# Second norm of a decoder trunk: scaled on VectorE in one pass, transposed by DMA

**Profile.** One profiled execution on the slowest core, in us unless ns is written; L12 is line 12 of the kernel. 1 busy time (PEld: TensorE's weight loads), 2 busy tenths in 40 slices (PEclk: granted clock), 3 DMA queues, 4 the chain that ended last, 5 costly groups with the idle time before them and its releaser, 6 DMA issues.

```text
span 2794.9 us, 41615 instructions; the slowest of 8 cores (2788.0 to 2794.9 us)
## 1 busy us (share of the span) xinstructions
PE 2696.2 (96%) x14838; PEld 1350.3 (48%) x14838; DVE 1188.7 (43%) x1929; ACT 777.0 (28%) x1304; POOL 563.6 (20%) x688
## 2 busy tenths in 40 slices
PE   3889999999999999999989999999999999999998
PEld 2455444444566544444445554444445654444443
DVE  4546332414536623233464662322344473324146
ACT  3426642010433510101253441011023362010103
POOL 3505300000420800000152270000023153000001
PEclk7989999999999999999999999999999999999999
DMA  8647435230043562321363464222103371232202
GB/s 217 118 108 136 77 76 84 32 44 16 4 94 91 88 83 38 41 41 19 91 180 99 97 87 61 41 38 38 16 16 57 101 111 24 31 50 34 38 16 121
DMA packets 236731, 192.31 MB, mean 69 GB/s; under 512 B 79800, under 2 KB 194036, under 8 KB 236276
## 3 DMA queue, kind: packets, MB, share of 16 engines
q0 software_dynamic: 134144, 94.91, 24.4%
q1 hardware_dynamic: 99252, 88.45, 11.2%
q10 hardware_dynamic: 3136, 6.29, 0.7%
HBM read 233.89 MB, written 30.93 MB: 95 GB/s over the span
## 4 chain that ended last, share of the span: by engine, by line
PE 92%; DMA 2%; issue 2%; POOL 1%; SPq 1%; ACT 1%; DVE 1%; POOLq 0%; ACTq 0%; DVEq 0%
PE bank L312 77%; PE bank L459 8%; PE bank L383 2%; PE bank L322 2%; PE bank L403 2%; PE bank L404 2%; SPq L299 1%; DMA wlF<-conv_w 1%; DMA pbuf<-yst 0%; DMA out<-ost 0%; POOL rsd L1078 0%; PE bank L443 0%; PE bank L497 0%; DMA toe_scratch<-stg 0%; POOL hb L1096 0%
## 5 line engine op out<-in xcount | busy, mean ns | idle before, releaser
L312 PE MATMUL bank<-hT,ring 128*128 128x512 bf16 x5632 | 1226.7, 379 | 0.0
L312 PEld LDWEIGHTS bank<-hT,ring 128*128 128x128 bf16 x5632 | 549.6, 98 | 656.5
L794 DVE TENSOR_TENSOR act<-t,bank 128x512 bf16<-128x512 f32 x352 | 242.0, 688 | 931.0 <-PE bank L312 903.1
L312 PE MATMUL bank<-wd,act 128*128 128x512 bf16 x2816 | 620.7, 380 | 3.7 <-DVE act L794 3.7
L677 DVE TENSOR_TENSOR x_sb<-x_sb,bank 128x512 f32<-128x512 f32 x640 | 437.2, 687 | 319.8 <-PE bank L312 250.3
L1052 ACT ACTIVATE t<-bank 128x512 f32<-128x512 f32 x352 | 209.3, 595 | 1299.7 <-PE bank L312 1299.4
L312 PEld LDWEIGHTS bank<-wd,act 128*128 128x128 bf16 x2816 | 276.0, 98 | 337.3 <-issue 7.3
L1140 POOL DMA_DIRECT2D ring<-w_gate_up x88 | 77.6, 891 | 809.6 <-PE bank L312 729.4
L459 PE MATMUL bank<-w_out_sb,hT 128*128 128x512 bf16 x1024 | 230.2, 379 | 0.0
L1096 POOL TENSOR_SCALAR hb<-x_sb,rsd 128x1024 bf16<-128x1024 f32 x70 | 201.1, 2873 | 12.6 <-POOL rsd L1078 11.2
L312 PE MATMUL bank<-w_ag,hT 128*128 128x384 bf16 x1024 | 176.2, 329 | 2.4 <-DVE yst L580 1.6
(11 more groups left out here) (129 smaller groups left out, 1583.1 us busy)
## 6 DMA issues: line engine op xcount, KB each, us to landing
ring<-w_gate_up POOLq DMA_DIRECT2D x88, 512.0 KB, 7.7
toe<-toe_scratch SPq DMA_DIRECT2D x96, 256.0 KB, 2.8
wd<-w_down POOLq DMA_DIRECT2D x12, 1536.0 KB, 12.3
x_sb<-x SPq DMA_DIRECT2D x32, 512.0 KB, 11.8
out<-ost SPq DMA_DIRECT2D x32, 512.0 KB, 2.9
w_ag<-w_in POOLq DMA_DIRECT2D x8, 768.0 KB, 20.1
toe_scratch<-stg ACTq DMA_DIRECT2D x4, 1536.0 KB, 12.4
w_uvz<-w_in POOLq DMA_DIRECT2D x8, 768.0 KB, 13.3
```

The source lines that it names most:

```text
L312: ins = e.matmul(out, a, b, start=(n == 0), stop=(n == len(pairs) - 1))
L794: e.tensor_tensor(out=act[:, f - f0, j * NT:(j + 1) * NT], in0=tt_[n % 2][:], in1=bank[BK("up", s, l, f, j)][:], op=ALU.mult).then_inc(BK. ...
```

**Starting point.**

| | us |
|---|---|
| time, median of 3 runs (lowest, highest) | 2810.75 (2799.1, 3036.61) |
| time of the profiled execution | 2796.55 |
| span of its slowest core (core 4; all: 2788.0 to 2794.9) | 2794.9 |
| TensorE busy | 2696.2 (96%) |
| VectorE busy | 1188.7 (43%) |
| ScalarE busy | 777.0 (28%) |
| GpSimd busy | 563.6 (20%) |
| TensorE's share of the chain that ended last | 92% |
| mean granted TensorE clock, by core | 0.982 to 0.985 |

**Computes.**

```python
def rms_norm(x, g):
    xf = x.astype(jnp.float32)
    y = xf * lax.rsqrt(jnp.mean(xf * xf, axis=-1, keepdims=True) + RMS_EPS)
    return (y * g.astype(jnp.float32)).astype(x.dtype)

def reference(x, ...):          # x: (16, 2048, 1024) float32, DEPTH = 2, D_FF = 2816
    for l in range(DEPTH):
        h = rms_norm(x, norm1_g[l])
        z = h @ w_in[l]
        ...                     # three token mixers: ya, yb, yc
        x = x + jnp.concatenate([ya, yb, yc], axis=-1) @ w_out[l]
        h = rms_norm(x, norm2_g[l])                    # the second norm
        gate, up = jnp.split(h @ w_gate_up[l], 2, axis=-1)
        x = x + (jax.nn.silu(gate) * up) @ w_down[l]
    return rms_norm(x, final_g)
```

**Modification.** VectorE computes x * rstd * norm2_g of a chunk in one `scalar_tensor_tensor` into hb (`hb_g`), with norm2_g spread over 128 partitions in a new tile gB. A DMA with transposition, issued from ScalarE's queue (`h_move`), writes hb into hT. The transposes on TensorE, their evictions and the scaling on GpSimd and ScalarE go. gB lies at the end of the region of wd and is loaded by GpSimd's queue where wd's first piece was; that piece is now loaded after the last `hb_g`. A square's scratch output is the chunk's own hb buffer, so it waits for the move of four chunks earlier.

```diff
+    gB = alloc("gB", [128, D], F32, rD(8192))
...
+    d_g = Count(nc, "dma_g", values, 16)
+    d_h = [Count(nc, "dma_h%d" % i, values, 16) for i in range(4)]
...
             if f == 0:
-                e.wait_ge(dv_.sem, dv_.at("bank", "T", (2, s, l), 4 * j + 3))
+                for q in range(4):
+                    e.wait_ge(d_h[q].sem, d_h[q].at(s, l, j))
...
-                if tc >= 3:
-                    norm_tr(t2, tc - 3)
...
+        def hb_g(s, l, tc):
+            tag = (2, s, l)
+            if tc == 0:
+                e.wait_ge(d_g.sem, d_g.at(s, l))
+            if tc >= 4:
+                e.wait_ge(d_h[tc % 4].sem, d_h[tc % 4].at(s, l, tc // 4 - 1))
+            e.wait_ge(gp_.sem, gp_.at("rstd", tag, tc))
+            e.scalar_tensor_tensor(out=hb_of(tag, tc)[:], in0=x[:, tc, :], scalar=rsd[:, 2, tc:tc + 1], in1=gB[:],
+                                   op0=ALU.mult, op1=ALU.mult).then_inc(dv_.up("hb", tag, tc), 1)
...
-                if tc >= 3:
-                    norm_put(t2, tc - 3)
+                if tc >= 2:
+                    hb_g(s, l, tc - 2)
+            hb_g(s, l, 14)
+            hb_g(s, l, 15)
...
+            elif tag[0] == 2:
+                rest = hb_of(tag, tc)[:]
+                if tc >= 4:
+                    e.wait_ge(d_h[tc % 4].sem, d_h[tc % 4].at(tag[1], tag[2], tc // 4 - 1))
...
+        def h_move(s, l, tc):
+            j, q = tc // 4, tc % 4
+            e.wait_ge(dv_.sem, dv_.at("hb", (2, s, l), tc))
+            e.dma_start(out=hT[:, j, :, q * 128:(q + 1) * 128], in_=hb_of((2, s, l), tc)[:],
+                        transpose=True).then_inc(d_h[q].up(s, l, j), 16)
...
                 square(t2, tc)
-                if tc > 0 and hb_on_act(t2, tc - 1):
-                    hb_act(t2, tc - 1)
+                if tc >= 3:
+                    h_move(s, l, tc - 3)
...
-            hb_act(t2, 15)
+            for tc in range(13, NTC - 1):
+                h_move(s, l, tc)
...
+                    if n == 1:
+                        h_move(s, l, NTC - 1)
...
             e.wait_ge(dv_.sem, dv_.at("yb", s, l, NJ - 1, 2))
-            load_wd(s, l, 0)
+            e.dma_start(out=gB[:], in_=norm2_g_d[l].partition_broadcast(128)).then_inc(d_g.up(s, l), 16)
             t2 = (2, s, l)
             for tc in range(NTC):
-                hb_scale(t2, tc)
+                rstd(t2, tc)
...
+            e.wait_ge(dv_.sem, dv_.at("hb", t2, NTC - 1))
+            load_wd(s, l, 0)
```

More of the change, by code:

```diff
@@ L539, in tensor_engine @@
                             gate_up(s, l, f, j)
[L540 to L544, removed]
                     for tc in range(NTC):
@@ L797, in vector_engine @@
                     n += 1
[L798 to L802, removed]
                     if ci == LASTC:
```

**After the run.** Run time went up by 2.4%.

The change makes the kernel slower: the ratio to the kernel before is 1.0242, 95% interval 1.0159 to 1.0326, at 2868.3, 2868.5 and 2881.95 us. Each of these comparisons is between executions in which no die ran at a lower clock than the other; others took up to some 500 us more, with either kernel, and are left out. The interval reaches across 2%, so that it is slower is shown, and by how much over or under 2% is not.

The account below looks back on a forecast made before the run. The prediction took TensorE to bound the kernel where the change acts. With gB's wait and ScalarE's circle, the last move came 32 us later per pass, 128 in four, on a base of 2800: 2930 us, range 2820 to 3100.

Parts of the forecast that it names:

- gB behind the ring loads: Second norm's first scaling: gB, queued behind the ring loads, lands at about 938; VectorE stands from about 918, freeing no banks.
- The circle of square, move and next square: On ScalarE, each square waits for an earlier move to leave its buffer: period likely 5.5 us against TensorE's 3.5.
- The forecast's way to a kernel that is not slower: In the norm, gB lands near 930, moves match plain loads, period 4.0 us with issue hidden: 2810 us.
- the forecast's own sum: Norm's last move lands at 942 + 12 x 5.5 + 7 = 1015, against the fourth token group's earlier start at 982.9.
- The gain of 1%: TensorE sheds 8 transposes per chunk, about 0.42 us; over 64 chunks 27 us, all the change can give back.

**Why the prediction was right, and where it was off.**

The direction was right, and so was its first reason. The main cause of the loss is that the norm's weights norm2_g, spread over the partitions into the tile gB, are loaded by GpSimd's queue behind six ring loads of w_gate_up and land 20 to 32 us after their issue in each pass; VectorE stands before it, frees no PSUM banks, and TensorE stops for 54.8 to 62.0 us in all, on every core. With that load alone issued from ScalarE's queue the stops behind it were gone and the kernel took 2834 and 2838 us beside 2800 before: nearly half of the loss of about 68 us came back. The rest did not, since new stops came up, 28.6 and 9.6 us on the slowest core, for two tiles that ScalarE makes (cn and hT).

- **gB behind the ring loads.** The forecast had it land 23 us after its issue, with VectorE and then TensorE standing; the second pass measured 22.3, the four passes of that core 20.2 to 32.4. Right in mechanism and near in size.
- **The circle of square, move and next square.** This is the step that failed. A square writes its scratch output into the buffer that the move of four chunks earlier must leave, so a slow move holds ScalarE. The forecast counted square, issue and landing one after the other, 5.5 us against TensorE's 3.5, and drew 24 of its 32 us per pass from that. The trace shows the issue beginning 0.1 us after the square begins, the move landing 2.8 us after that in the median, and so a period of 3.04 us, below TensorE's 3.49. Single later moves stretched it, as to 3.97, and TensorE ran on. With the squares' scratch output in a tile of its own, which cuts the circle, and nothing else changed, the ratio was 1.0205, inside the change's own interval of 1.0159 to 1.0326. The forecast's way to a kernel that is not slower asked for this hidden issue and for gB near 930, some 15 us after its issue; the first came, the second did not.
- **That is why 128 us were forecast and about 68 came.** With TensorE's 3.49 in place of 5.5 the forecast's own sum gives 942 + 12 x 3.49 + 7 = 991, 8 us later than before in each pass and 32 in four. The 68 so hold costs that the forecast did not price. The largest on the slowest core is that the load of w_down's first piece, moved behind the norm, is issued within about a microsecond of the last move. Where it went first, a move landed after 16 us instead of 2.8, and the gate matmuls waited up to 13.8 us. This wait differs from core to core, 0.7 to 25.8 us in all, and the slowest core sets the time. With that load held until the move had landed, this wait was gone; the ratio, 1.0175, still lies inside the change's interval. The others are the first pass, whose gB landed only after 32.4 us and cost a stop of 24.2, and the lower clock behind each stop, about 2 us.
- **The circle does bind when a move is slow.** The late gB had hidden this: moves began when the ring loads were done. With gB from ScalarE's queue and w_down's load held until the last move had landed, the first move ran beside the ring loads, took 11 us, held ScalarE's next square for 10.01 and TensorE behind it for 8.07; the kernel stayed at 1.009, some 2826 us. Cutting the circle in that kernel brought 2794 and 2798 us, level with the kernel before.
- **The gain of 1% is real but small.** TensorE's period per chunk fell from 3.90 to 3.49 us, worth some 26 us in 64 chunks. Only with two of the three ring slots loaded after the norm as well, beside the two mended loads, did the kernel come out ahead, at 0.9958 (0.9923 to 0.9992). That the moves meet the weight loads is shown by this: none took over 7.8 us, where the first had taken 11. For gB it is not: it still took 8.4 to 9.8 us. In the profiled execution of that kernel three cores kept nearly the whole 1%, with spans of 2767.7 to 2768.2 us beside 2788.0 to 2794.9 before. The slowest, 2791.6, fell 23.2 us behind the fastest in the third pass before the change's part of it began, at a granted clock as low as 0.73 of 2.4 GHz beside 0.97; why it fell there stays open.

The Trainium skill has a rule that bears on this, on the page "DMA: Bandwidth & Descriptors", section "Rules for kernel authors": spreading transfers over the issuing engines brings no bandwidth, since all run on the same 16 DMA engines. The runs agree in part: from another queue gB still took 9.3 to 10.8 us beside the ring loads, where a like broadcast of 512 KB (final_g, from SyncE's queue, in the kernel before) took 3.4; but it took 20 to 32 in the queue behind them, so leaving that queue was worth over 10 us of latency.

**What to carry to other kernels.**

Before work is moved from an engine to a DMA, look at what the DMA engines do in that same stretch, and at the queue in which each new transfer would stand: a share of DMA time that is low over the span can be full just there. Follow a late transfer on through every engine that waits in order, here VectorE to the banks and ScalarE to the next tile, until the engine that sets the end. And mend all such meetings before the idea is judged: each wait that was taken away here let the next one show, and three edits together (gB from another queue, w_down's load after the last move, two ring slots after the norm) turned 2.4% slower into 0.4% faster.

**What the runs showed of the hardware that was not expected.**

- The issue of a DMA with transposition takes 1.23 us of ScalarE's queue in the median (1.45 in the row shown), yet the square ahead of it runs at the same time: issue at 1008.04 within the square from 1007.95 to 1009.01.
- A move of 256 KB issued 0.35 us behind the load of 1536 KB landed after 16 us; issued 0.47 us ahead of it, TensorE did not wait for it. On another core a move that began 0.48 us ahead but whose issue took 2.41 us was late too, with a wait of 13.01 us.
- After 13.9 us without a matmul the granted clock of TensorE was 0.56 of 2.4 GHz over the next 6 us and 1.00 from there on.
